# Two weight chunks in one transfer: rows of 16 KB into two adjoining buffers, from chunk 31 on

### What does this kernel compute?

```python
proj = x @ w_in                              # (512, 1024) @ (1024, 10240)
c_h, c_b, c_c, dq, dk, dv, mq, gl = split(proj)
out_a = (c_b * conv3(c_c * c_h)) @ w_conv_out
out_b = rms_norm(diff_attention(dq, dk, dv, rel_bias, lam)) * (1 - lam_init) @ w_diff_out
mk, mv = split(mem @ w_mem_kv)
out_c = softmax(mq mk^T / 16) mv @ w_mem_out
ga, gb, gc = split(sigmoid(gl + b_gate))
x = layer_norm(alpha * x + (ga * out_a + gb * out_b + gc * out_c) @ w_o)
x = layer_norm(alpha * x + square(relu(x @ w_mlp1)) @ w_mlp2)
```

### What does the change do?

From the chunk with index 30 on, two chunks that follow each other in the stream form a unit, but for mT (index 42) and the last two chunks, which stay alone; that makes 33 pairs. In HBM the two lie side by side, so that a row of the pair has 16 KB, and one transfer of 2 MB brings both into two adjoining buffers and signals one semaphore. The choice of buffers looks for the two adjoining ones that are free first; SyncE waits for both before it issues. Everything that TensorE and the other engines compute, and its order, is as before.

```diff
@@ -216,23 +216,57 @@
 CLOSED_BY = {SLOTS - 2: ("mix_mem", 0), SLOTS - 1: ("mix_x", 7)}
 
 
+def units():
+
+    found, c = [], 0
+    while c < len(CHUNKS):
+        two = CHUNKS[c:c + 2]
+        n = 2 if c >= PAIRS_FROM and len(two) == 2 and not set(two) & {("mT", 0), *ENDING} else 1
+        found.append(tuple(CHUNKS[c:c + n]))
+        c += n
+    return found
+
+
+PAIRS_FROM = 30
+UNITS = units()
+
+WIDE = [*range(0, SLOTS - 1, 2), *range(SLOTS, SLOTS + len(OPENED_BY), 2)]
+
+
 def raw_slots():
 
-    free = [(-1, slot, None) for slot in range(SLOTS)]
-    free += [(SCHEDULE.index(step), SLOTS + i, step) for i, step in enumerate(OPENED_BY)]
+    free = {slot: (-1, None) for slot in range(SLOTS)}
+    free.update({SLOTS + i: (SCHEDULE.index(step), step) for i, step in enumerate(OPENED_BY)})
     slots, before = [], []
-    for chunk in CHUNKS:
-        free.sort()
-        at = next(i for i, f in enumerate(free) if f[1] not in CLOSED_BY or gone(chunk) < SCHEDULE.index(CLOSED_BY[f[1]]))
-        _, slot, step = free.pop(at)
-        slots.append(slot)
-        before.append(step)
-        free.append((gone(chunk), slot, SCHEDULE[gone(chunk)]))
+    for unit in UNITS:
+        last = max(gone(chunk) for chunk in unit)
+        usable = [slot for slot in free if slot not in CLOSED_BY or last < SCHEDULE.index(CLOSED_BY[slot])]
+        if len(unit) == 2:
+            places = [(slot, slot + 1) for slot in WIDE if slot in usable and slot + 1 in usable]
+        else:
+            places = [(slot,) for slot in usable]
+        place = min(places, key=lambda p: (max(free[slot][0] for slot in p), p))
+        before.append([free[slot][1] for slot in place])
+        slots += place
+        for slot, chunk in zip(place, unit):
+            free[slot] = (gone(chunk), SCHEDULE[gone(chunk)])
     return slots, before
 
 
-SLOT, SLOT_BEFORE = raw_slots()
-SLOT_USE = [SLOT[:c].count(s) for c, s in enumerate(SLOT)]
+SLOT, BEFORE = raw_slots()
+
+
+def landings():
+
+    count, found = [0] * (SLOTS + len(OPENED_BY)), {}
+    for unit in UNITS:
+        slot = SLOT[CHUNK_NO[unit[0]]]
+        count[slot] += unit[0] not in CHUNKS[:FIRST]
+        found.update({chunk: (slot, count[slot]) for chunk in unit})
+    return found
+
+
+LANDED = landings()
 
 
 def build(nc, stream, consts, gate_in, bias_table, ln_in, out, bias_rows):
@@ -311,7 +345,11 @@
         att_n = at("att_n", F + 5, [P, HB], F32)
         ln_rows = at("ln_rows", A + 8, [P, NB], F32)
 
-        raw = [at(f"raw{i}", kb, [P, CHUNK], F32) for i, kb in enumerate(slot_at)]
+        wide = {i: at(f"wide{i}", slot_at[i], [P, 2 * CHUNK], F32) for i in WIDE}
+        assert all(slot_at[i + 1] == slot_at[i] + 8 for i in WIDE)
+        raw = [wide[i] if i in wide else wide[i - 1][:, CHUNK:] if i - 1 in wide else at(f"raw{i}", kb, [P, CHUNK], F32)
+               for i, kb in enumerate(slot_at)]
+        raw = [r[:, 0:CHUNK] for r in raw]
 
         xo = consts_sb[:, 0:KT * TH].rearrange("p (k t) -> p k t", t=TH)
         table_sb = consts_sb[:, KT * TH:KT * TH + 154]
@@ -381,9 +419,8 @@
         y_done, out_stored = sem("y_done"), sem("out_stored")
 
         def wait_loaded(eng, chunk):
-            c = CHUNK_NO[chunk]
-            first_use = sum(SLOT[i] == SLOT[c] for i in range(FIRST))
-            eng.wait_ge(raw_ready[SLOT[c]], 16 * (SLOT_USE[c] + 1 - first_use))
+            slot, n = LANDED[chunk]
+            eng.wait_ge(raw_ready[slot], 16 * n)
 
         def near_count(chunk):
 
@@ -448,8 +485,7 @@
 
         @block.sync
         def _(sp):
-            def wait_slot(c):
-                step = SLOT_BEFORE[c]
+            def wait_slot(step):
                 if step is None:
                     return
                 if step[0] in ("chunk", "near"):
@@ -470,15 +506,21 @@
             for k in range(KH):
                 for c in range(FIRST):
                     sp.dma_start(tile(raw[SLOT[c]], k), piece(c, k)).then_inc(tile_ready[c][k], 16)
-            for c, chunk in enumerate(CHUNKS):
+            for i, unit in enumerate(UNITS):
+                c = CHUNK_NO[unit[0]]
                 if c < FIRST:
                     continue
-                wait_slot(c)
-                if chunk in ENDING:
+                for step in BEFORE[i]:
+                    wait_slot(step)
+                if unit[0] in ENDING:
                     for k in range(KH):
-                        sp.dma_start(tile(raw[SLOT[c]], k), piece(c, k)).then_inc(end_ready[ENDING.index(chunk)][k], 16)
+                        sp.dma_start(tile(raw[SLOT[c]], k), piece(c, k)).then_inc(end_ready[ENDING.index(unit[0])][k], 16)
                     continue
-                sp.dma_start(raw[SLOT[c]][:], stream[c]).then_inc(raw_ready[SLOT[c]], 16)
+                if len(unit) == 2:
+                    rows_of_two = bass.AP(stream.tensor, c * P * CHUNK, [[2 * CHUNK, P], [1, 2 * CHUNK]])
+                    sp.dma_start(wide[SLOT[c]][:], rows_of_two).then_inc(raw_ready[SLOT[c]], 16)
+                else:
+                    sp.dma_start(raw[SLOT[c]][:], stream[c]).then_inc(raw_ready[SLOT[c]], 16)
                 if c == FIRST:
                     sp.dma_start(consts_sb[:], consts).then_inc(table_loaded, 16)
                 if c == FIRST + 1:
@@ -1262,7 +1304,8 @@
     for chunk in CHUNKS[:FIRST] + ENDING:
 
         chunks[chunk] = chunks[chunk].reshape(P, KH, NB).transpose(1, 0, 2)
-    stream = np.stack([chunks[c].reshape(P, CHUNK) for c in CHUNKS])
+    stream = np.concatenate([np.concatenate([chunks[c].reshape(P, CHUNK) for c in unit], axis=1).reshape(-1) for unit in UNITS])
+    stream = stream.reshape(len(CHUNKS), P, CHUNK)
 
     def columns(v, n):
         return v.reshape(n, P).T
```

### What does the profiler show before the change?

One profiled execution on the slowest core, in us unless ns is written; L12 is line 12 of the kernel. 1 busy time (PEld: TensorE's weight loads), 2 busy tenths in 40 slices (PEclk: granted clock), 3 DMA queues, 4 the chain that ended last, 5 costly groups with the idle time before them and its releaser, 6 DMA issues.

```text
span 332.4 us, 4690 instructions; the slowest of 8 cores (327.6 to 332.4 us)
## 1 busy us (share of the span) xinstructions
PE 304.1 (91%) x1940; PEld 172.5 (52%) x1940; DVE 107.9 (32%) x230; ACT 59.8 (18%) x129; POOL 7.4 (2%) x21
## 2 busy tenths in 40 slices
PE   6999999999999999999999999999889976667693
PEld 3434464545445557777767798656255423313241
DVE  0008997684956664112111123222130000000003
ACT  1100062461011353223211122220000000000000
POOL 0000200000000000000004000000000000000000
PEclk9999999999999999999999999999979999989999
DMA  7999999999999999999999999999999999999931
GB/s 170 324 322 342 308 342 326 329 344 336 337 341 336 345 329 346 319 338 341 336 340 317 332 332 342 335 326 348 331 333 337 336 333 344 334 333 339 317 123 37
DMA packets 16980, 105.42 MB, mean 317 GB/s; under 512 B 2176, under 2 KB 2440, under 8 KB 4800
## 3 DMA queue, kind: packets, MB, share of 16 engines
q1 hardware_dynamic: 16464, 104.50, 94.0%
q0 software_dynamic: 480, 0.60, 0.7%
q10 hardware_dynamic: 16, 0.02, 0.1%
HBM read 104.83 MB, written 0.28 MB: 316 GB/s over the span
## 4 chain that ended last, share of the span: by engine, by line
PE 75%; DMA 21%; DVE 1%; issue 0%; ACTq 0%; DVEq 0%
PE acc L915 31%; DMA raw<-stream 20%; PE part L935 18%; PE part L1136 7%; PE part L915 6%; PE part L1172 2%; PE turn L1153 2%; PE turn L1101 1%; PE turn L1115 1%; PE turn L1108 1%; DMA gate_rows<-gate_in 1%; PE turn L1064 1%; PE turn L1125 1%; PE turn L1090 1%; PE turn L1070 1%; PE acc L1038 0%
## 5 line engine op out<-in xcount | busy, mean ns | idle before, releaser
L915 PE MATMUL acc<-raw,consts_sb 128*64 128x256 f32 x512 | 59.6, 383 | 0.0
L935 PE MATMUL part<-raw,raw 128*128 128x512 f32 x128 | 58.9, 620 | 0.0
L915 PEld LDWEIGHTS acc<-raw,consts_sb 128*64 128x64 f32 x512 | 35.1, 137 | 24.1 <-issue 8.3
L935 PEld LDWEIGHTS part<-raw,raw 128*128 128x128 f32 x128 | 25.1, 199 | 32.9 <-issue 32.7
L915 PE MATMUL part<-raw,h 128*64 128x512 f32 (+1 forms) x144 | 31.8, 574 | 9.1 <-DMA raw<-stream 9.0
L915 PE MATMUL acc<-raw,x 128*64 128x256 f32 x256 | 31.5, 395 | 7.6 <-DMA raw<-stream 7.5
L915 PEld LDWEIGHTS acc<-raw,x 128*64 128x64 f32 x256 | 18.5, 142 | 22.1 <-DMA raw<-stream 13.1
L780 DVE TENSOR_SCALAR stage<-acc 128x256 f32<-128x256 f32 x8 | 3.4, 425 | 70.3 <-PE acc L915 70.3
L915 PEld LDWEIGHTS part<-raw,h 128*64 128x64 f32 x144 | 9.4, 139 | 25.2 <-DMA raw<-stream 14.1
L831 DVE SCALAR_TENSOR_TENSOR near_ch<-raw,consts_sb,near_ch 128x512 f32<-128x512 f32 x28 | 18.8, 745 | 0.0
L831 DVE SCALAR_TENSOR_TENSOR near_cc<-raw,consts_sb,near_cc 128x512 f32<-128x512 f32 x28 | 18.8, 745 | 0.0
(11 more groups left out here) (162 smaller groups left out, 303.7 us busy)
## 6 DMA issues: line engine op xcount, KB each, us to landing
raw<-stream SPq DMA_DIRECT2D x95, 1024.0 KB, 27.3
raw<-stream SPq DMA_DIRECT2D x16, 256.0 KB, 9.3
skew<-bias_rows POOLq DMA_DIRECT2D x4, 136.0 KB, 9.5
consts_sb<-consts SPq DMA_DIRECT2D x1, 341.0 KB, 11.5
out<-rows SPq DMA_DIRECT2D x2, 128.0 KB, 1.8
onehot_sb<-bias_table SPq DMA_DIRECT2D x1, 73.0 KB, 13.7
gate_rows<-gate_in ACTq DMA_DIRECT2D x4, 5.0 KB
sides<-gate_in POOLq DMA_DIRECT2D x4, 1.0 KB, 6.5
```

The source lines that it names most:

```text
L915: mm = pe.matmul(dst[a * T:(a + 1) * T], stationary[a], moving[a], start=start, stop=stop)
L935: mm = pe.matmul(part[f][:], w[:, cols], tile(raw[SLOT[CHUNK_NO["xT", half]]], k), start=half == 0 and k == 0, stop=half == 1 and k == KH - 1)
```

### How fast was the old version?

| | before |
|---|---|
| time, median of 3 runs | 331.18 us (330.06 to 331.27) |
| profiled execution: its time, its span on the slowest core | 334.2 us, 332.4 us |
| spans of the 8 cores | 327.6 to 332.4 us |
| mean granted TensorE clock of the 8 cores | 0.981 to 0.991 |
| TensorE matmul busy | 304.1 us, 91% |
| VectorE, ScalarE busy | 107.9 us, 59.8 us |
| read from HBM by one core | 104.83 MB, 316 GB/s over the span |
| share of the stream's queue in the time of 16 DMA engines | 94.0% |
| the chain that ended last: PE, DMA | 75%, 21% |

### Faster or slower?

Change in run time: +0.78%.

| | before | after |
|---|---|---|
| time, median (range, runs) | 330.73 us (330.06 to 331.27, 4) | 333.27 us (332.96 to 333.56, 4) |
| ratio to before, 95% interval | | 1.0078 (1.0053 to 1.0102) |
| profiled execution: time, span of the slowest core | 334.2 us, 332.4 us | 333.56 us, 331.8 us |
| mean granted clock of the 8 cores | 0.981 to 0.991 | 0.971 to 0.982 |
| packets; MB moved by one core | 16980; 105.42 | 12228; 105.41 |

The kernel became slower by 0.8%.

A forecast was written before the change was run, and what follows sets the result against it. The prediction took the kernel to be bound by its weight stream, plus a tail: 331.2 us, less 0.6 for longer rows, plus 1.2 for matmuls at the end, gave 331.8 us, range 327.6 to 335.2 us.

The forecast's parts named there:

- the direction: Whole kernel: forecast 331.8 us from 331.2 us, slightly slower, called no change that matters.
- the term for the end: At the end of the kernel: down6 0 lands with down6 1, leaving 48 matmuls instead of 40, about 1.2 us more.
- The kernel is bound by the stream: Where the change acts: time is the weight stream's bytes over its rate, plus a tail; DMA engines busy 0.99 to 1.00.
- Long rows save almost nothing: In the pairs' 69 MB, about 206 us at 335 GB/s: no cost per row seen, 0.3% or 0.6 us allowed.
- The queue does not run dry for the later issue: In the stream: waiting one or two chunks more leaves the queue filled, with about nine chunks from issue to landing.
- The end costs 8 more matmuls at 5.80/40 us, 1.2 us: Behind the last landing: down6 0's 8 matmuls, before run ahead of it, are now left, costing about 1.2 us.
- The sum: Whole kernel: 331.2 us, less 0.6 for rows, plus 1.2 at the end, gives 331.8 us.
- the most likely case, within 0.5%: Whole kernel: time stays within 0.5% of before, chance 0.41.
- slower by over 0.5%: Whole kernel: time rises by over 0.5%, chance 0.28; a starved queue with one 3 us gap would give about 334.8 us.

### Why the direction was right and the term for the end too small

**The main cause of the measured +0.8% is the last pair.** Because down6 0 and down6 1, the two chunks ahead of the last two, land as one, TensorE comes out of its last wait with down6 0 still undone. With the last pair brought as two transfers and the other 32 pairs kept, the kernel went from 1.0082 to 1.0033 times before on one chip, and its mean fell by 1.8 us (0.7 to 3.0). The last pair alone, made on the kernel before, gave 1.0053 times before (1.0020 to 1.0086) on another chip, 1.3 us by the medians and 1.8 us by the ratio. A cost of 1.8 us would be some two thirds of the 2.5 us that the change cost, and the interval reaches from under a third to all of it; the rest stays open, as said below.

- *The kernel is bound by the stream.* Right on the chip of the measured result: the DMA share is 1.00 over 60 to 210 us on every core, before and after. On a chip whose cores had a mean clock of 0.92 to 0.96 it was only in part so: in 100 to 110 us TensorE ran at 0.81 on four cores, and the stream idled there even in the kernel before, with a DMA share down to 0.38; at the end those four cores did not wait for the stream any more.
- *Long rows save almost nothing (0.6 us allowed).* No run contradicts it. After moved 338 to 341 GB/s in 210 to 300 us on its first chip, before 333 to 337 there, but before reached 338 to 341 on another chip; and two transfers with rows of 8 KB in the same buffers moved 334 to 339 where long rows moved 334 to 340. Whether 0.3% is there can't be told, so no run shows the 0.6 us. The Trainium skill, "DMA: Bandwidth & Descriptors", section "Bandwidth", gives about 358 GB/s as a core's share of HBM when both cores of a pair read; the 333 to 341 GB/s of these traces lie below it, at either row length.
- *The queue does not run dry for the later issue.* Right for the chip of the measured result, with less in reserve than before: for the transfers issued in 150 to 180 us the median from issue to landing fell from 23.2 us (of nine chunks) to 14.2 us (of four pairs), with the share at 0.99 to 1.00. On the chip with the lower clock it failed: the pairs left the stream idle for 4.5 to 7.5 us more on cores 4 to 7, and the kernel with 32 pairs took 340.6 us (one execution) against 333.44. With rows of 8 KB in the same pairs of buffers the holes stayed and the ratio was 1.0245 (1.0161 to 1.0329), so they belong to the buffers, the waits and the common signal, and not to the long row. By the kernel's text, a pair waits for the later of two buffers, and one buffer lies unused from the chunk with index 38 to that with index 97; which of the two takes more of the reserve was not tested.
- *The end costs 8 more matmuls at 5.80/40 us, 1.2 us.* That work moves behind the last wait was told rightly; its size is the step that failed. The 40 matmuls behind the last wait are not alike: 8 of down6 1 are 128x512 and 32 of down7 are 128x256. The trace of before says so when the line is asked for its forms:

```profile
L915 PE MATMUL part<-raw,h x40: 379/379/644, 320.4 to 325.8; 128*64 128x256 f32 x32, 128*64 128x512 f32 x8
```

  The 8 that were added are 128x512, and with them came the small step `turn` that before was done ahead of the last wait. Together they hold up the rest by 2.24 us (core 1 of after: 313.76 to 316.00 us); 0.4 us come back since the 40 behind them then run in 5.39 instead of 5.80 us. That makes 1.8 us at the full clock (7.6 us behind the wait, not 5.8), and 3.3 to 3.5 us (9.15 to 9.27 us) on the four cores where the eight ran at the lower one.
- *The clock was left out.* Fewer landings make longer waits: ahead of the last pair the slowest core waited 2.89 us at once, where before two waits stood there, of 0.50 us ahead of down6 0 and of 1.52 us ahead of this:

```profile
315.52 1.95 PE L915 MATMUL acc<-raw,x 128*64 128x256 f32 x16 [1.52 <-DMA raw<-stream]
```

  On four of the eight cores of after the granted clock was at 1.2 GHz when the pair landed, and the eight matmuls took 3.40 to 3.57 us instead of 1.94. The Trainium skill, "TensorE: Matmul & The Clock Gate", Part 1, says that the clock falls to half after TensorE has been idle. The trace agrees on those four cores; on core 2 the eight took 1.94 us after 3.21 us of idling, so the length of the wait just before doesn't decide it alone. On the slowest core the lower clock cost 1.6 us behind the last wait, but a core that did not pay there ended only 0.3 us earlier, and on a second chip the slowest core of the changed kernel ran these matmuls in 1.94 us and the ratio was 1.0082 all the same. So the clock is not needed for the measured slowdown.

The sum was 331.8 us, 0.6 us above the 331.2 us of before; measured were 333.27 us against 330.73 us, 2.5 us above. The range of 327.6 to 335.2 us held it, the most likely case, within 0.5%, did not come, and slower by over 0.5%, given 0.28, did. With 1.8 us for the end in place of 1.2 the sum would have been 332.4 us, and without the 0.6 us for the long rows 333.0 us. That the range held is in part the luck of the chip: on the one with the lower clock 32 of the 33 pairs already took 340.6 us.

What stays open: with the last pair apart the kernel still stood at 1.0033 (0.9992 to 1.0075), so up to 0.75% may belong to the other 32 pairs even at the higher clock, or nothing. Two things in its trace could be such a cost, and neither was tested: on three of its eight cores the last wait is now for the pair ahead, so that down6 0 no longer follows a wait of its own; and the mean granted clock stays at 0.968 to 0.981, where before had 0.981 to 0.991 on the first chip.

### What carries over to other kernels?

When the last wait of a kernel is for a transfer, count what is left behind that wait, and merge no transfers there: the work of the first half, done in the shadow of the second until now, comes out of it. Cost that work by the rows of its own shape, with the small steps that ride in the same gap, and look at the granted clock as well. Merging transfers of a busy stream saved nothing here that could be told, as its rate did not depend on the rows, and it took reserve from the queue, which showed only where the consumer ran slower.

### What did the runs show of the hardware?

- The same kernel before had an unbroken stream at mean granted clocks of 0.981 to 0.991, and on a chip with 0.92 to 0.96 a stretch of 10 us with a DMA share of 0.38 on one core; its median moved only from 330.73 to 333.44 us (0.8%). The kernel with 32 pairs took about 2% more than before on the latter chip (one execution), against 0.3% (-0.1% to 0.75%) on a chip with a clock of 0.97 to 0.98.
- Half the rows for 69 MB and 33 signals fewer, together 4752 packets, moved the stream's rate by nothing that could be told from the difference between executions: in 210 to 300 us a core moved 333 to 341 GB/s with rows of 8 KB and 334 to 344 with rows of 16 KB, over four traces each.
- The granted clock behind a wait differs from core to core. In the changed kernel on two chips and in the kernel with the last pair alone, the first eight matmuls of the last pair took 3.27 to 3.68 us on ten cores, behind waits of 2.28 to 4.15 us, and 1.89 to 1.94 us on the others, one of them behind a wait of 3.43 us.
